# A list-scheduled 4-layer hybrid decoder trunk: other PSUM banks for the norms, x loaded ahead of the weights, the final norm written to scratch, gates earlier

## The edit

The sums of a norm go to bank 6 or 7 in turn, and the projections around them (`wout_and_norm`, the last pass of `ffn`) rotate over banks 0 to 5. The projections right behind a norm (`zu`, the first two `fgu` units) take banks 0 to 3 and 4 to 7 block by block. The first block of x is loaded in four pieces, the first weights wait for pieces of it, and the second block waits for the first; the table preparation of the first layer runs at ordinary priority, with the table TW after WBF and the kernel table KF after the first conv projection. The final norm writes its result to scratch rows, stores from there, and loads the next half's x as soon as a row is read. In the first half two gate output tiles (instead of one) are computed ahead of the GLU. The additions to x get the priority of an eviction. The scratch has 10 rows instead of 8 and the weight ring 6 slots instead of 7.

```diff
@@ -25,7 +25,7 @@
 FFN_PASSES = ((0, 12), (12, 10))
-def unit_table():
+def unit_table(npj=1):
...
@@ -37,13 +37,14 @@
         win("cv", (512 + 256 * f0, 128), (1024 + 256 * f0, 128))
         win("zb", (256 * f0, 256))
         win("cv", (640 + 256 * f0, 128), (1152 + 256 * f0, 128))
-    win("gg", (2048, 128), (3072, 128))
+    for j in range(npj):
+        win("gg", (2048 + 128 * j, 128), (3072 + 128 * j, 128))
     u.append(("glu", "w_glu", 0, 4, [(0, 512)]))
     for j in range(8):
-        if j:
-            win("gg", (2048 + 128 * j, 128), (3072 + 128 * j, 128))
         if j % 2 == 0:
             u.append(("wb", "w_branch", 0, 8, [(128 * j, 256)]))
+        if j >= npj:
+            win("gg", (2048 + 128 * j, 128), (3072 + 128 * j, 128))
     for jh in range(4):
         u.append(("wo", "w_out", 0, 8, [(256 * jh, 256)]))
     for (t0, nt) in FFN_PASSES:
@@ -175,7 +176,7 @@
             free[e] = end
             if o.sem is not None:
                 if o.nbytes > 400000:
-                    pipe = max(pipe, end) + o.nbytes / 180.0
+                    pipe = max(pipe, end) + o.nbytes / 230.0
                     end = pipe
                 end += 1900.0
             for x in succ[i]:
@@ -305,12 +306,12 @@
     def sb(name, shape, dt=F32):
         return es.enter_context(nc.sbuf_tensor(name, list(shape), dt))
-    NSLOT = 7
+    NSLOT = 6
     X = sb("X", [128, 8, NCOL])
     H = sb("H", [128, 8, NCOL], BF16)
     R = sb("R", [128, 16, NCOL], BF16)
     RING = sb("RING", [128, NSLOT, 2048], BF16)
-    NSCR = 8
+    NSCR = 10
     SW = 520
     SCR = sb("SCR", [128, NSCR, SW])
     CIN = sb("CIN", [128, 256 + NCOL])
@@ -343,7 +344,7 @@
     dsems = {k: es.enter_context(nc.semaphore(f"d_{k}")) for k in dsem_names}
     S = Sched()
-    st = {"bank": 0, "banks": list(range(7)), "scr": 0, "ld": 0, "st": 0}
+    st = {"bank": 0, "nb": 6, "banks": list(range(7)), "scr": 0, "ld": 0, "st": 0}
     def bank():
         lst = st["banks"]
@@ -429,11 +430,17 @@
     LATER = 20000
-    seq = [(half, l, i) for half in range(2) for l in range(DEPTH) for i in range(len(UNITS))]
+    def blocks(half):
+        if half == SAMPLE_HALF:
+            return [(0, 384), (384, 384), (768, 256 + NS)]
+        return [(0, 512), (512, 512)]
+
+
+    seq = [(half, l, UNITS.index(u)) for half in range(2) for l in range(DEPTH) for u in unit_table(4 // len(blocks(half)))]
     ust = {"issued": 0, "next": 0, "done": 0}
     over = set()
-    def issue_unit():
+    def issue_unit(deps=()):
         i = ust["issued"]
         if i >= len(seq):
             return
@@ -441,7 +448,7 @@
         slot = i % NSLOT
         o, n = UOFF[ui], ULEN[ui]
         S.op("pool", lambda e: e.dma_start(out=RING[:, slot, 0:n], in_=wseq[l, :, o:o + n]),
-             writes=[("w", slot)], dma_sem=f"w{slot}", cost=600.0, nbytes=512 * n)
+             writes=[("w", slot)], deps=deps, dma_sem=f"w{slot}", cost=600.0, nbytes=512 * n)
         ust["issued"] = i + 1
     class WU:
@@ -480,8 +487,6 @@
     memset(IDF[:], 0.0, ["IDF"])
     S.op("pool", lambda e: e.affine_select(out=IDF[:], in_=IDF[:], pattern=[[-1, 128]], compare_op=ALU.not_equal,
                                            fill=1.0, base=0, channel_multiplier=1), reads=["IDF"], writes=["IDF"], cost=300.0)
-    for _ in range(NSLOT):
-        issue_unit()
     memset(HC[:], 0.0, [("HC", l_, f) for l_ in range(DEPTH) for f in range(4)])
     memset(CONVST[:], 0.0, [("CONVST", l_, f) for l_ in range(DEPTH) for f in range(4)])
     memset(BXB[:], 0.0, ["BXB"])
@@ -577,32 +582,6 @@
             yield
-        tk = ["TW"]
-        cp(TW[:, 0, :, 0:1], AB[:, 4, q0:q0 + 16].rearrange("p (q o) -> p q o", o=1), ["AB"], tk)
-        cp(TW[:, 1, :, 0:1], AB[:, 5, q0:q0 + 16].rearrange("p (q o) -> p q o", o=1), ["AB"], tk)
-        n_ = 1
-        while n_ < 128:
-            tb = PRS[:].rearrange("p a b -> p (a b)")
...
-            n_ *= 2
-
         load(w[1][:, :, :], bch_in[l], kW[1])
         for z in range(2):
             for (t_, kt_, zz) in ((w[0], kW[0], 2 + z), (ach, kA, z)):
@@ -621,6 +600,32 @@
                 yield from cmul(w[1 - cu], kW[1 - cu], w[cu], kW[cu], bc(ach, [[0, 2], [1, 256]]), bc(ach, [[0, 2], [1, 256]], 256), kA2)
                 cu = 1 - cu
+        tk = ["TW"]
+        cp(TW[:, 0, :, 0:1], AB[:, 4, q0:q0 + 16].rearrange("p (q o) -> p q o", o=1), ["AB"], tk)
+        cp(TW[:, 1, :, 0:1], AB[:, 5, q0:q0 + 16].rearrange("p (q o) -> p q o", o=1), ["AB"], tk)
+        n_ = 1
+        while n_ < 128:
+            tb = PRS[:].rearrange("p a b -> p (a b)")
...
+            n_ *= 2
+
         cmr = lambda z: bc(AB[:, z, q0:q0 + 16], [[0, 2], [1, 16], [0, 16]])
         def v4(t):
@@ -655,14 +660,15 @@
                 yield from cmul_s(w[cu], kW[cu], src, ks, 0, 1, conj=True)
                 src, ks = w[cu], kW[cu]
+        yield "kernels"
         for f in range(4):
-            b = f if PF["first"] else 7
+            b = 2 + f % 2 if PF["first"] else 7
             S.group()
             for ri in range(2):
                 for rg in range(4):
                     q = 4 * f + rg
                     mm(PS[32 * rg:32 * rg + 32, b, 0:256], BXB[:, ri, q, :], CAF[:, ri, 0:8, q, :], ri == 0, ri == 1,
-                       ["BXB", "CAF"], [("ps", b)], tile_position=(0, 32 * rg))
+                       ["BXB", "CAF"], [("ps", b)], 0, EVICT, tile_position=(0, 32 * rg))
             S.endgroup()
             yield
             for rg in range(4):
@@ -678,12 +684,6 @@
         load(SCV[:], scv_in[l], ["SCV"])
         act(SSTB[:], SST[:], AF.Copy, ["SST"], ["SSTB"])
         store(sconv_o[l, :, 0], SCV[:, 1], ["SCV"])
-
-
-    def blocks(half):
-        if half == SAMPLE_HALF:
-            return [(0, 384), (384, 384), (768, 256 + NS)]
-        return [(0, 512), (512, 512)]
     def proj(w, mt, src, name, c0, n, kts=None, b=None):
         if b is None:
@@ -696,9 +696,9 @@
         S.endgroup()
         return b
-    def proj_by_row(outs, c0, n):
-
-        bs = [bank() for _ in outs]
+    def proj_by_row(outs, c0, n, bs=None):
+
+        bs = [bank() for _ in outs] if bs is None else bs
         for k in range(8):
             S.group()
             for (w, mt), b in zip(outs, bs):
@@ -707,9 +707,10 @@
             S.endgroup()
         return bs
-    def norm_block(gname, gidx0, out_h, c0, n):
+    def norm_block(gname, gidx0, out_h, c0, n, half=None):
+        st["nb"] = 13 - st["nb"]
         act(EPSC[:, 2:3], EPSC[:, 0:1], AF.Ln, ["EPSC"] + gk("X", 0, c0, n), ["EPSD"])
-        b = bank()
+        b = st["nb"]
         for kt in range(8):
             act(H[:, kt, c0:c0 + n], X[:, kt, c0:c0 + n], AF.Square, gk("X", kt, c0, n), gk("H", kt, c0, n))
             mm(PS[:, b, 0:n], ONESB[:], H[:, kt, c0:c0 + n], kt == 0, kt == 7, gk("H", kt, c0, n) + ["ONESB"], [("ps", b)], 0, EVICT)
@@ -717,9 +718,25 @@
         act(SCR[:, i, 0:n], PS[:, b, 0:n], AF.Ln, [("ps", b), "EPSC"], sk(i), bias=EPSC[:, 0:1], scale=1.0 / D)
         act(SCR[:, i, 0:n], SCR[:, i, 0:n], AF.Exp, sk(i), sk(i), scale=-0.5)
         for kt in range(8):
-            dst, nm = (H, "H") if out_h else (X, "X")
-            stt(dst[:, kt, c0:c0 + n], X[:, kt, c0:c0 + n], pcol(gname, gidx0 + kt), SCR[:, i, 0:n], ALU.mult, ALU.mult,
-                gk("X", kt, c0, n) + ["PT"] + sk(i), gk(nm, kt, c0, n))
+            xv = X[:, kt, c0:c0 + n]
+            if out_h:
+                stt(H[:, kt, c0:c0 + n], xv, pcol(gname, gidx0 + kt), SCR[:, i, 0:n], ALU.mult, ALU.mult,
+                    gk("X", kt, c0, n) + ["PT"] + sk(i), gk("H", kt, c0, n))
+                continue
+            if kt == 0:
+                st["scr"] = (i + 1) % NSCR
+            o = scr()
+            if o == i:
+                o = scr()
+            stt(SCR[:, o, 0:n], xv, pcol(gname, gidx0 + kt), SCR[:, i, 0:n], ALU.mult, ALU.mult,
+                gk("X", kt, c0, n) + ["PT"] + sk(i), sk(o))
+            n0 = min(n, 1024 - c0)
+            if n0 > 0:
+                store(yp[half, :, kt, c0:c0 + n0], SCR[:, o, 0:n0], sk(o))
+            if n0 < n:
+                store(ysm[:, kt, :], SCR[:, o, max(n0, 0):n], sk(o))
+            if half == 0:
+                load(X[:, kt, c0:c0 + n], xp[1, :, kt, c0:c0 + n], gk("X", kt, c0, n))
     YA, YS, UT = 0, 4, 8
     MT = [4, 5, 6, 7, 12, 13, 14, 15]
@@ -730,10 +747,11 @@
         g = PF["g"]
         if g is None:
             return
-        S.bias = LATER
+        S.bias = 0 if PF["first"] else LATER
         for _ in range(n):
             try:
-                next(g)
+                if next(g) == "kernels" and PF["first"]:
+                    return True
             except StopIteration:
                 PF["g"] = None
                 break
@@ -741,20 +759,21 @@
     def pf_finish():
         while PF["g"] is not None:
-            pf_step(64)
+            if pf_step(64):
+                break
     SEQ_LH = [(h_, l_) for h_ in range(2) for l_ in range(DEPTH)]
     def add_x(j, c0, n, b):
```

(93 more changed lines are left out.)

## The program it belongs to

```python
h = _rmsnorm(x, norm1_g)
z = h @ w_in                                               # (N, L, N_IN)
zb, zc, zv, zu, ga, gs = jnp.split(z, cuts, axis=-1)
conv_out, new_buf = _conv_causal(zc * zv, conv_buf, conv_w, conv_b)
ya = zb * conv_out
ys, hr, hi = _s5(zu, h0_re, h0_im, ...)                    # complex diagonal scan, 32 groups x 64 states
gy = jax.nn.gelu(ys, approximate=False)
ys = gy * jax.nn.sigmoid(gy @ w_glu + b_glu)
oa = ya @ w_branch[:CONV_WIDTH]
ob = ys @ w_branch[CONV_WIDTH:]
m = jax.nn.sigmoid(ga) * oa + jax.nn.sigmoid(gs) * ob
x = x + m @ w_out
h2 = _rmsnorm(x, norm2_g)
gate, up = jnp.split(h2 @ w_gate_up, [D_FF], axis=-1)
x = x + (jax.nn.silu(gate) * up) @ w_down
```

## The kernel as it stood

| what | before |
|---|---|
| median of 3 runs | 3939.65 us (3939.05 to 3947.82) |
| profiled execution | 3935.73 us |
| span of its slowest core | 3934.2 us |
| spans of the 8 cores | 3923.4 to 3934.2 us |
| TensorE (PE) busy | 3572.0 us, 91% |
| VectorE (DVE) busy | 1995.8 us, 51% |
| ScalarE (ACT) busy | 1129.3 us, 29% |
| mean granted TensorE clock | 0.969 to 0.971 |
| chain that ended last | PE 79%, DVE 7%, issue 6%, ACT 4%, DMA 4% |

### One profiled run, no edit

One profiled execution on the slowest core, in us unless ns is written; L12 is line 12 of the kernel. 1 busy time (PEld: TensorE's weight loads), 2 busy tenths in 40 slices (PEclk: granted clock), 3 DMA queues, 4 the chain that ended last, 5 costly groups with the idle time before them and its releaser, 6 DMA issues.

```text
span 3934.2 us, 66094 instructions; the slowest of 8 cores (3923.4 to 3934.2 us)
## 1 busy us (share of the span) xinstructions
PE 3572.0 (91%) x23741; PEld 1998.5 (51%) x23936; DVE 1995.8 (51%) x3848; ACT 1129.3 (29%) x2080; POOL 279.5 (7%) x518
## 2 busy tenths in 40 slices
PE   3589998999999999999969999899998899989998
PEld 1244444444444444444436566556665566656665
DVE  4786227742387225762258722577226772265423
ACT  2425122430235112351223512235122341223312
POOL 1000000000000000000000000000000000000000
PEclk9889999999999999999989999999999999999999
DMA  4223543434434344435453344343543334333343
GB/s 94 51 52 54 91 65 65 78 64 78 69 58 80 65 70 70 77 52 92 62 130 74 58 82 70 55 80 60 83 63 55 75 67 80 60 55 69 69 77 76
DMA packets 96381, 277.96 MB, mean 71 GB/s; under 512 B 13248, under 2 KB 21312, under 8 KB 96064
## 3 DMA queue, kind: packets, MB, share of 16 engines
q0 software_dynamic: 72576, 243.30, 37.5%
q1 hardware_dynamic: 23488, 30.42, 2.4%
HBM read 506.97 MB, written 9.98 MB: 131 GB/s over the span
## 4 chain that ended last, share of the span: by engine, by line
PE 79%; DVE 7%; issue 6%; ACT 4%; DMA 4%; SPq 1%; DVEq 0%; ACTq 0%; another core or an unknown queue 0%
PE ps L398 79%; DVE PRS L409 3%; DMA PRS<-chd 3%; SPq L381 1%; ACT R L402 1%; ACT SCR L402 1%; DVE H L415 1%; ACT KF L402 1%; DVE SCR L415 1%; DVE SCR L409 1%; ACT L402 0%; DVE R L409 0%; DVE GS L797 0%; DMA yp<-X 0%; DMA GS<-cst 0%
## 5 line engine op out<-in xcount | busy, mean ns | idle before, releaser
L398 PE MATMUL ps<-H,RING 128*128 128x512 bf16 (+2 forms) x12052 | 2208.5, 342 | 117.7 <-ACT SCR L402 29.0
L398 PEld LDWEIGHTS ps<-H,RING 128*128 128x128 bf16 x12160 | 1193.2, 99 | 1078.7 <-issue 192.8
L398 PE MATMUL ps<-R,RING 128*128 128x512 bf16 (+2 forms) x6344 | 1175.0, 339 | 18.3 <-DVE R L409 10.4
L402 ACT ACTIVATE SCR<-ps 128x512 f32<-128x512 f32 (+2 forms) x840 | 426.4, 513 | 1871.6 <-PE ps L398 1803.0
L398 PEld LDWEIGHTS ps<-R,RING 128*128 128x128 bf16 x6400 | 627.4, 98 | 513.0 <-issue 29.4
L409 DVE TENSOR_TENSOR R<-SCR,ps 128x272 bf16<-128x272 f32 (+2 forms) x520 | 297.2, 583 | 931.7 <-PE ps L398 849.6
L443 POOL DMA_DIRECT2D RING<-wseq x504 | 266.2, 529 | 3608.5 <-PE ps L398 3412.2
L409 DVE TENSOR_TENSOR X<-X,ps 128x384 f32<-128x384 f32 (+2 forms) x480 | 275.7, 582 | 430.3 <-PE ps L398 422.1
L409 DVE TENSOR_TENSOR PRS<-PRS 128x256 f32<-128x256 f32 (+2 forms) x436 | 208.3, 484 | 104.5 <-DMA PRS<-chd 79.0
L402 ACT ACTIVATE H<-X 128x384 bf16<-128x384 f32 (+2 forms) x360 | 188.9, 542 | 213.6 <-DVE X L409 211.6
L409 DVE TENSOR_TENSOR SCR<-SCR,ps 128x272 f32<-128x272 f32 (+1 forms) x320 | 181.0, 581 | 75.1 <-PE ps L398 59.3
(11 more groups left out here) (69 smaller groups left out, 1196.1 us busy)
## 6 DMA issues: line engine op xcount, KB each, us to landing
RING<-wseq POOLq DMA_DIRECT2D x376, 512.0 KB, 5.9
RING<-wseq POOLq DMA_DIRECT2D x64, 384.0 KB, 4.4
RING<-wseq POOLq DMA_DIRECT2D x64, 320.0 KB, 4.1
X<-xp SPq DMA_DIRECT2D x8, 1024.0 KB
PRS<-chd SPq DMA_DIRECT2D x32, 128.0 KB
yp<-X SPq DMA_DIRECT2D x4, 1024.0 KB, 11.7
yp<-X SPq DMA_DIRECT2D x4, 768.0 KB, 3.6
GS<-bst SPq DMA_DIRECT2D x8, 256.0 KB
```

The source lines that it names most:

```text
L398: return S.op("pe", lambda e: e.matmul(out, lhsT=lhsT, rhs=rhs, start=start, stop=stop, **kw), reads=reads, writes=writes, mode=pmode(lhsT ...
L402: return S.op("act", lambda e: e.activation(out=out, in_=in_, func=func, **kw), reads=reads, writes=writes, cost=180.0 + 0.83 * numel(out) ...
```

## On the chip

New time over old: 0.9687, so faster.

The changed kernel took 3804.1 and 3833.6 us; executions in which half of the chip was slowed by more than 1% are left out, and in the one of 3833.6 us four cores still had a clock of 0.972 to 0.976 where the others had 0.980 or more. Against the kernel before, that is a ratio of 0.9687 (95% interval 0.9594 to 0.978), some 123 us faster (0.0313 of 3939.65). The profiled execution took 3804.12 us (3935.73 before), and the median span of its eight cores is 3794.7 us (3926.7 before).

What follows compares the result with a forecast made beforehand. The prediction took PE, 91% busy, as the bound, so only its 362 us of idle time could be won back. Its terms, 45 + 12 + 15 = 72 us, gave 3868 us, range 3830 to 3905.

Steps and rivals of the forecast that it cites:

- 45 us at the start: First layer's start: VectorE starting about 25 us earlier plus reordered preparation filling another 20 us of its idle time, 45 us.
- 12 at the turn between the two halves: Between the halves: with the norm in scratch, the next half's x loads earlier, put at 12 us.
- the third term: Steady layers: norm banks, eight banks behind a norm, earlier gates and faster evictions shorten ScalarE and VectorE waits, 15 us.
- 25 were forecast: At the start: VectorE begins about 25 us earlier, from loading half of x first, holding weights back, table inputs earlier.
- The other 20 us of the forecast: At the start: reordered table preparation fills another 20 us of VectorE's remaining 50 us of idle time.
- The other side that the forecast named: First layer and later weights: new order and 6 slots delay them by more than is won, near 3955 us; slower 0.05.

## Afterwards

### Why the prediction was too cautious

The forecast was 3868 us, 72 us faster, made of 45 us at the start, 12 at the turn between the two halves and 15 in the later layers. The direction was right; the step that failed is the third term, which put 15 us where 89.1 were won. The changed kernel won 123 us (ratio 0.9687, 0.9594 to 0.978).

**The main cause of the measured gain** is that PE, 91% busy before, waits far less for ScalarE and VectorE where a norm joins two stages in the later layers: the mixers and the first feed-forward passes take 89.1 us less (median of eight cores), where 15 were forecast. About a third of that, 29.3 us, is not idle time at all (PE's idle time in these stages falls by 59.8 us) but matmuls at the full instead of the half clock: PE's busy time at half the clock in these stages is 93.5 us before and 20.8 us in the changed kernel (median of eight cores, by the clock records of the traces). Four edits carry it; put into the kernel before in three steps, they together took 81.8 us off the same stages:

- The priority of the matmuls that make the SSM kernel table KF, and eight PSUM banks in turn behind a norm. Put into the kernel before, these two alone won 41.5 us (median spans; ratio 0.9895), with the second half's mixers down by 51.8 us. Before, four groups that share one PSUM bank stood at the head of such a mixer and PE waited 8.5 us for ScalarE to empty it, then 8.4 us for the first projections' banks.
- The priority of the additions to x. On top of those two and of separate banks for the norm sums it won 20.7 us, in the first half's first feed-forward passes (535.2 to 514.2 us): the last two additions of a block no longer stand behind the eight norm multiplications (5.39 us) of the block before.
- The separate banks of the norm sums, put in between these two, won 11.4 us.

Taken out one at a time of the changed kernel, the parts cost 66 us (banks), 73 us (KF priority) and 56 us (start), more than the whole gain of 132 us in median span. The parts act on one another, so these numbers must not be added.

**The start** was forecast right: 45 us, and the first layer took 42.5 us less. VectorE's wait for the table input cst fell from 41.3 to 5.3 us, and its first operation on it begins at 18.4 instead of 44.8 us, 26.4 us earlier, where 25 were forecast. PE's wait for the first squares fell from 50.7 to 13.4 us. The other 20 us of the forecast, for the reordered preparation, were not tried by themselves; 42.5 less 26.4 leaves 16. With the old start put back into the changed kernel the first layer took 361.5 instead of 304.6 us. That is 14.4 us more than in the kernel before (347.1) and no measure of the old start: the KF matmuls with their new priority then hold PE for 58.7 us, until their input table CAF is ready, where PE waited 11.0 us for it in the kernel before.

**The turn between the halves** was forecast at 12 us, from an earlier load of x, and gave 2.2. The load of x does start earlier: the first one is issued 2.8 us ahead of the last weight load of the first half's feed-forward (1879.0 against 1881.8 us) instead of 13.2 behind it (1983.4 against 1970.2). But the wait only changed its place. All engines' waits of the changed kernel, 1850 to 1950 us:

```profile
DVE SCR L416 <- ACT SCR L403: 19.7, 3, 18.1
...
ACT EPSC L403 <- DMA X<-xp: 13.6, 2, 12.9
ACT H L403 <- DMA X<-xp: 12.8, 12, 3.2
PE ps L399 <- ACT EPSC L403: 11.1, 1, 11.1
```

ScalarE reaches the next half's norm, waits 12.9 us for x, and behind it the second block's final norm stands too, VectorE with it for 18.1 us. Then x arrives piece by piece, and ScalarE waits another 12.8 us in 12 pieces. Behind the last weight load, ScalarE's wait for the first piece ends after 10.1 us instead of 22.6, but its eighth square of the first block begins only after 23.3 us instead of 26.7, and the first projection of the new half starts after 28.2 us instead of 30.1 (medians of eight cores). The DMA moved 186 GB/s in 50 us around this place, with 207 before. That the queue of stores, x and weights sets this time was read from the traces and not tried alone.

**How the third term came out wrong.** It took a small share of four wait sums (ACT R, ACT SCR, DVE SCR, DVE R, 118.8 us), left out the wait for KF (31.9 us from 400 to 3900 us), and priced a wait by its length alone, with nothing for the clock. PE waits of the kernel before from 400 to 3900 us:

```profile
PE ps L398 <- ACT R L402: 41.4, 44, 2.2
PE ps L398 <- ACT KF L402: 31.9, 15, 2.5
```

In the changed kernel, from 355 to 3765 us, no wait for KF is left, and of the other one

```profile
PE ps L399 <- ACT R L403: 13.2, 16, 2.0
```

So these two waits alone fell by 60.1 us, four times the term. In the first 23 us of a mixer of the second half the granted clock was 0.78 before and 1.00 in the changed kernel. The Trainium skill, page "TensorE: Matmul & The Clock Gate", section "Wait — 56ns, not 53.3ns?", gives 426.7 ns from start to start at 1.2 GHz and 215.7 at 2.4 GHz for 512 columns; here the traces show 425 behind a gap of 4.56 us (1.70 us for four) and 215 without one (0.86 us for four), so the trace agrees at both.

The other side that the forecast named, a delay of the first layer and of later weights by the new order and the six slots (3955 us), did not show: the first layer took 42.5 us less, and no wait of PE in the changed kernel is put down to a weight transfer.

The gates ahead of the GLU, the larger scratch and the smaller ring were not tried alone. The kernel before with KF priority, banks, norm banks and additions has a median span of 3853.2 us, 58.5 over the changed kernel; 50.3 of that lie in the first layer (354.9 against 304.6). Of the rest, 12.9 us lie in the mixers of the first half (646.0 against 633.1), about half of the 24.2 won there, and the half clock is gone there only in the changed kernel (20.5 us of it in the kernel with the four edits). Two gate tiles ahead of the GLU are computed in that half alone, but that they are the cause is not shown. The mixers of the second half show a loss: 661.3 us with KF priority and banks alone, 673.5 in the changed kernel, where PE waits up to 7.2 us for ScalarE at a place that had no such wait before. Which edit brings that wait was not tried.

### What to carry to other kernels

On a kernel that is 91% busy, sum the waits by the place where they recur (here the join of a norm and the projections behind it, in every layer), count every small one, and price each with the slower matmuls behind it, read from the clock of that window (here 59.8 us of idle time taken away came with 29.3 us of faster matmuls). With a list scheduler, small matmuls and small additions that feed the next stage need a priority of their own: each engine takes its instructions in the order given, so a group that waits 2 us, or an addition behind 5.39 us of other work, stops all behind it. A priority can hurt as well: where the input is late, as CAF in the first layer with the old start, it held PE for 58.7 us.

### What the runs showed of the hardware that was not expected

A gap of 4.56 us on PE was followed by matmuls at half the speed (1.70 us instead of 0.86 for four of 512 columns), with a mean granted clock of 0.83 over 20 us around it. Shorter gaps in a row went with a lower clock too: four waits of 2.0 to 2.3 us for ScalarE, with 0.4 to 0.6 us of matmuls between, stand in the 23 us with a granted clock of 0.78. Over the whole kernel PE's busy time fell by 19.0 us with the same matmuls, as the granted clock rose from 0.971 to 0.981 (the slowest cores).
